# Gate and up weight loads of four blocks asked for one at a time, every third step

**Trace summary.** One profiled execution on the slowest core, in us unless ns is written; L12 is line 12 of the kernel. 1 busy time (PEld: TensorE's weight loads), 2 busy tenths in 40 slices (PEclk: granted clock), 3 DMA queues, 4 the chain that ended last, 5 costly groups with the idle time before them and its releaser, 6 DMA issues.

```text
span 816.6 us, 12922 instructions; the slowest of 8 cores (807.3 to 816.6 us)
## 1 busy us (share of the span) xinstructions
PE 766.3 (94%) x4972; PEld 462.1 (57%) x5020; DVE 343.6 (42%) x750; ACT 288.2 (35%) x736; POOL 211.7 (26%) x278
## 2 busy tenths in 40 slices
PE   2789999899899999999999999999999999999997
PEld 1567777565555554555545555455554775466643
DVE  3383777776765431513224223322323333332125
ACT  1374778677552231223312222122311232222133
POOL 1274777556631122300320003200120003200010
PEclk9787999999999999999999999999999999999999
DMA  8999699944259798922440223202340035222001
GB/s 158 179 211 200 126 215 234 199 136 146 100 125 192 170 163 199 172 49 81 126 108 16 71 71 105 68 17 71 80 124 0 18 97 127 46 64 56 1 2 64
DMA packets 71182, 89.54 MB, mean 110 GB/s; under 512 B 36488, under 2 KB 52746, under 8 KB 71121
## 3 DMA queue, kind: packets, MB, share of 16 engines
q0 software_dynamic: 22800, 32.02, 24.9%
q1 hardware_dynamic: 47313, 56.04, 23.4%
q10 hardware_dynamic: 1008, 0.65, 0.4%
HBM read 89.01 MB, written 17.66 MB: 131 GB/s over the span
## 4 chain that ended last, share of the span: by engine, by line
PE 67%; DMA 2%; DVE 2%; issue 1%; POOL 1%; ACT 1%; SPq 0%; ACTq 0%; DVEq 0%; POOLq 0%
PE PS L612 19%; PE PS L589 17%; PE PS L596 17%; PE PS L687 6%; PE PS L571 2%; PE PS L677 1%; DMA pT<-pbf 1%; DMA y_p<-xn 1%; DMA xn<-sc_x 1%; POOL hb L1476 0%; DVE PS L1293 0%; ACT sig_x L980 0%; PE PS L661 0%; DVE xn L1297 0%; PE PS L532 0%
## 5 line engine op out<-in xcount | busy, mean ns | idle before, releaser
L589 PE MATMUL PS<-hT,wg 128*128 128x384 bf16 (+2 forms) x1056 | 179.2, 313 | 3.0 <-ACT sg L914 2.4
L596 PE MATMUL PS<-hT,wu 128*128 128x384 bf16 (+2 forms) x1056 | 179.1, 313 | 0.8 <-DVE actT L1247 0.8
L589 PEld LDWEIGHTS PS<-hT,wg 128*128 128x128 bf16 x1056 | 102.2, 98 | 60.5 <-ACT sg L914 3.2
L596 PEld LDWEIGHTS PS<-hT,wu 128*128 128x128 bf16 x1056 | 103.2, 98 | 55.2 <-DVE actT L1247 1.0
L1247 DVE TENSOR_TENSOR actT<-PS,sg 128x384 bf16<-128x384 f32 (+2 forms) x116 | 60.2, 519 | 153.8 <-PE PS L596 142.6
L914 ACT ACTIVATE sg<-PS 128x384 f32<-128x384 f32 (+2 forms) x116 | 53.1, 458 | 147.4 <-PE PS L589 116.6
L438 PE MATMUL PS<-hT,wA 128*128 128x256 bf16 (+1 forms) x576 | 77.7, 293 | 3.8 <-DMA wA<-w_in 3.8
L1420 POOL TENSOR_SCALAR stats<-stats 128x1 f32<-128x1 f32 (+1 forms) x50 | 12.5, 251 | 241.8 <-ACT hb L820 104.6
L1464 POOL TENSOR_TENSOR Pn<-Sb,stats 128x768 bf16<-128x768 f32 (+3 forms) x36 | 47.3, 1315 | 83.6 <-DVE stats L1206 77.9
L438 PEld LDWEIGHTS PS<-hT,wA 128*128 128x128 bf16 x576 | 59.1, 104 | 15.7 <-issue 4.2
L892 ACT ACTIVATE Sb<-Sb,stats 128x193 f32<-128x193 f32 (+3 forms) x132 | 57.6, 444 | 21.6 <-DVE stats L1192 20.6
(11 more groups left out here) (170 smaller groups left out, 944.7 us busy)
## 6 DMA issues: line engine op xcount, KB each, us to landing
xn<-x_p SPq DMA_DIRECT2D x16, 512.0 KB, 7.0
xr<-x_p SPq DMA_DIRECT2D x16, 512.0 KB, 6.0
sc_x<-xr SPq DMA_DIRECT2D x16, 512.0 KB, 7.4
xn<-sc_x SPq DMA_DIRECT2D x16, 512.0 KB, 4.0
xn<-sc_x POOLq DMA_DIRECT2D x11, 512.0 KB, 4.6
y_p<-xn SPq DMA_DIRECT2D x11, 512.0 KB, 2.6
wg<-w_gate POOLq DMA_DIRECT2D x4, 1024.0 KB, 17.6
wu<-w_up POOLq DMA_DIRECT2D x4, 1024.0 KB, 23.8
```

What stands on the lines that cost most here:

```text
L589: m = pe.matmul(PF[gbank][:, 0:n], wg[blk][:, k, cc:cc + 128], hT2[:, k, 0:n], start=(k == 0), stop=(k == 7))
L596: m = pe.matmul(PF[ubank][:, 0:n], wu[blk][:, k, cc:cc + 128], hT2[:, k, 0:n], start=(k == 0), stop=(k == 7))
```

**Timings so far.**

| | before |
|---|---|
| times of three runs | 820.6, 836.11, 921.57 us |
| time of the profiled execution, span of its slowest core | 818.43 us, 816.6 us |
| spans of the eight cores | 807.3 to 816.6 us |
| PE busy | 766.3 us (94%) |
| DVE, ACT, POOL busy | 343.6, 288.2, 211.7 us |
| weight loads and other transfers issued by POOL, share of the 16 DMA engines | 24.9% |
| median landing of a gate load, of an up load (1024 KB) | 17.6 us, 23.8 us |

**Computes.**

```python
def _rmsnorm(x, g):
    xf = x.astype(jnp.float32)
    y = xf * lax.rsqrt(jnp.mean(xf * xf, axis=-1, keepdims=True) + RMS_EPS)
    return (y * g.astype(jnp.float32)).astype(x.dtype)
...
def _finish_layer(x, attn, pool, pe, w_out, g_mix_post, g_ffn_pre, w_ffn_gate, w_ffn_up,
                  w_ffn_down, g_ffn_post, w_ple, w_ple_gate):
    mix = jnp.concatenate([attn, pool.astype(attn.dtype)], axis=-1) @ w_out
    x = x + _rmsnorm(mix, g_mix_post)
    h = _rmsnorm(x, g_ffn_pre)
    f = (jax.nn.silu(h @ w_ffn_gate) * (h @ w_ffn_up)) @ w_ffn_down
    x = x + _rmsnorm(f, g_ffn_post)
    return x + jax.nn.sigmoid(x @ w_ple_gate) * (pe @ w_ple)
...
    q, k, v, u = _split_proj(xp, g_mix_pre[i], w_in[i])      # rmsnorm(x) @ w_in
    a = _prompt_attention(q, k, v, rel_bias_table, attn_sinks[i])   # 8 heads, window of 2 to 3 chunks of 64
    pl = _multiscale_pool(ext, pos_prompt, w_pool[i], pool_scale[i])
    xp = _finish_layer(xp, a, pl, ...)
```

**Change tried.** The issue of a block's two loads is split in two functions. For blocks 0 to 3 the gate load is issued at step 5, 11, 17 or 23 and the up load three steps after it, at step 8, 14, 20 or 26; before, both came at step 4, 8, 12 or 16. Block 4's pair stays at step 31. Sizes, buffers, semaphores and waits are the same.

```diff
-            def load_gate_up(blk):
+            def load_gate(blk):
                 c0, n = 512 * blk, 128 * BLK[blk]
                 pool.dma_start(out=wg[blk][:], in_=wgv[:, :, c0:c0 + n]).then_inc(ld_wg[blk], 16)
+
+            def load_up(blk):
+                c0, n = 512 * blk, 128 * BLK[blk]
                 pool.dma_start(out=wu[blk][:], in_=wuv[:, :, c0:c0 + n]).then_inc(ld_wu[blk], 16)
...
-                if n in (4, 8, 12, 16):
-                    load_gate_up(n // 4 - 1)
+                if n in (5, 11, 17, 23):
+                    load_gate((n - 5) // 6)
+                if n in (8, 14, 20, 26):
+                    load_up((n - 8) // 6)
                 if n == 31:
                     x1_load(3)
                     full_of(("ust",))
                     pool.wait_ge(d_dt, N_dt[(7, 1), 3])
-                    load_gate_up(4)
+                    load_gate(4)
+                    load_up(4)
```

**After the run.** Change in run time: +0.89%.

The changed kernel is slower: the ratio of its time to that of the kernel before is 1.0089, with a 95% interval of 1.0047 to 1.013, about 7.3 us of 820. Its median of six runs is 826.13 us against 820.65 us; the profiled execution took 825.25 us, where 818.43 us stood before. Disturbed executions, which both kernels have (up to 921.57 us before), are left out of the ratio.

What follows compares the result with a forecast made beforehand. PE was taken as nearly always busy where the change acts, losing only to short waits, its work unchanged. Sum: 818.43 - 3 + 1 = 816.4 us, named as 818 us because earlier times spread upward; range 811 to 834 us.

Steps and rivals of the forecast that it cites:

- no weight comes too late for its own use: Gate and up loads, last at step 26: even with the 23.8 us median landing doubled, nothing is lost by lateness.
- The prediction's own margin: Last gate or up load, at doubled landing time, is there 35 us before its use.
- 3 us would be won from contention: Full DMA stretch, 115 to 160 us: DVE's 3.6 us wait for the xr load should shrink to little, winning 3 us.
- the loads now beside the x1 rows would cost 1 us of new waits: Three halves now fall between 165 and 215 us, beside the x1 loads: 1 us of new waits.
- the strongest way to end slower: Loads running past step 17 delay x and x1 rows, 3.6 us in five places, about 836 us; over 2% slower: 0.04.
- its rival: Late x and x1 rows past step 17, 3.6 us each in five places, about 836 us; over 2% slower: 0.04.

**Why the prediction was wrong.**

The main cause of the slower time: the last two weight loads, block 3's gate at step 23 and its up at step 26, are in flight when the first two x1 rows are asked for. The first of these rows then lands in 8.7 to 10.9 us on the eight cores instead of 4.7 to 5.9 us, the second in 7.1 to 9.4 us instead of 4.3 to 5.6 us. ACT, which works its stream in order, waits in front of the squares of these rows, 5.0 and 4.3 us on the slowest core, and holds back the copy of the attention output for which PE waits. The three steps from 25 to 28 (timed by POOL's normalise in each) grow from a median of 21.1 us to 28.0 us, 6.9 us, and the time grows by 0.89%, about 7.3 us. With only these two loads moved in the kernel before, the time was 1.06% over it (0.63 to 1.49%). With single loads every two steps, the last of them at step 18 and landed before the first x1 row was asked for, the three steps took 21.2 us and the time was 0.9982 of that before (0.9954 to 1.001).

- That no weight comes too late for its own use was right. The first matmul on block 3 starts at 285.00 us without a wait, some 76 us after its last load has landed (195.58 + 13.7 = 209.3 us). The prediction's own margin for it is 37 us by its numbers and not 35 us.
- That 3 us would be won from contention was the first wrong term. The prediction read one wait of 3.6 us for an xr row (the input row for the residual) on the slowest core. On the eight cores before, this wait was 3.6, 2.5, 2.3, 0.7, 0.7 us and on three not there. After, it is gone everywhere, but four cores wait 2.2 to 3.2 us for an input row, where three waited 1.3 to 2.7 us, and the first 25 steps take a median of 141.0 us against 141.9 us: 0.9 us. Even these 0.9 us are not shown to come from the spreading: with only block 3 moved and the other three pairs left as before, the same steps took 140.4 us, and with single loads every two steps 141.8 us.
- That the loads now beside the x1 rows would cost 1 us of new waits was the step that failed most: it was 6.9 us. The 1 us had no row behind it. The mechanism had been named, as the strongest way to end slower, with a chance of 0.04 for a loss of over 2%, and it was priced from late xr rows that have a DVE behind them, at 3.6 us in each of five places; it struck two x1 rows with ACT behind them. The share of the DMA engines (0.48 and 0.37 in the two stretches before) is an average, and what counted was when a 512 KB row landed that an in-order engine was about to need.
- That these rows had little or nothing to spare could be read from the trace before. ACT already waited 1.0 to 2.4 us for the second x1 row on all eight cores, without any weight load near it. The first row looked safe, as nobody waited for it, but it landed 4.7 to 5.9 us after its request and ACT came to it 5.8 to 5.9 us after the request: a slack of 0 to 1.1 us. It is this first row that brought most of the new waits, from 0 to 2.9 us in the median; the wait for the second went from 1.8 to 2.8 us.
- That the delay of the first row reaches PE through ACT's order is shown by its removal. With all loads as in the change, but ACT's squares of an x1 row moved behind the copy that PE needs, the first row still landed 8.7 to 11.4 us after its request, and the three steps fell from 28.0 to 21.5 us. The second row was no test there, as it landed in 4.9 to 7.1 us. The Trainium skill, "PSUM — Partial Sum Buffer", section "Engine vs sequencer instructions", states that the queue of ScalarE is strictly first in, first out; the trace agrees, with the copy at 188.64 us right behind the squares that ended a wait of 4.98 us.
- The x1 load slows although it is asked for by SP and the weights by POOL. The DMA engines are full there, 1.13 from 182 to 188 us. The Trainium skill, "DMA: Bandwidth & Descriptors", section "Queues, rings and completion order", states that each DMA engine takes turns between its queues by packets; the landing of 10.2 instead of 5.2 us on the slowest core agrees, though no run here looks at single packets.
- A good part of the 6.9 us is PE's clock, a cost that neither the forecast nor its rival had a term for. PE's waits for the copy in the three steps grow by 4.2 us in the median (from 0.5 to 1.9 us before to 4.5 to 8.8 us after), and its busy time for the same 166 or 167 matmuls grows by 3.0 us, from 18.5 to 21.5 us, with the granted clock down from 1.00 to 0.84 to 0.94. On the slowest core PE, after 5.35 us of waiting, ran at 0.60 of full speed for 8 us, and after 3.46 us at 0.79; sixteen matmuls took 4.01 instead of 2.34 us.
- The prediction's 818 us was 816.4 us by its sum, raised for the spread; with 6.9 us in place of 1 and 0.9 in place of 3 the same sum, 818.43 - 0.9 + 6.9 = 824.4 us, is within 1 us of the profiled 825.25 us. That it comes so close is luck in part, as these are medians of the cores: from the slowest core before to the slowest after, the three steps grew by 11.5 us (21.4 to 32.9 us) and steps 1 to 25 shrank by 5.6 us (145.8 to 140.2 us).

**What to carry to other kernels.**

Before a prefetch is moved into a stretch where the DMA engines look idle, list the small loads asked for there and what stands behind each in its engine's stream. For each, compare two times in the trace before: from the request to the landing, and from the request to the moment the consumer comes to it. A load that nobody waits for can still have no slack; here the two times were 5.9 and 5.9 us on the slowest core, and that row took most of the delay. In this kernel a free share of the DMA engines was room for bytes and not for latency. Where a row may come late, placing its consumer behind the work that another engine needs can help, but count what the later consumer itself delays: here three steps became 6.5 us shorter and the next eight 2.8 us longer, and no faster time was shown.

**What the runs showed of the hardware.**

A 1 MB weight load in flight beside a 512 KB row on another queue lengthened the row's landing, from 5.2 to 10.2 us on the slowest cores and to 1.6 times its length in the median of the cores. An idle stretch of PE cost more than the stretch: 5.35 us of waiting was followed by 8 us at a granted clock of 0.60, and over the three steps the same matmuls kept PE busy 21.5 us instead of 18.5 us. And weight loads issued by POOL hold up those behind them: with a pair put in at step 16, the two single 1 MB loads that followed took 24.1 to 32.6 us and 16.2 to 24.2 us to land, where the same two loads took 12.5 to 17.6 us and 9.0 to 14.1 us in the changed kernel.
